# Compressed-branch convolution of a two-layer hybrid decoder step: from fp32 products to three rounded products over pairs of batches, with pages on two queues

**Profiler page.** The page is one execution under the profiler, slowest core; times in us unless marked ns, Lnnn a source line. Parts: engine busy times, 40 slices in busy tenths (PEclk is TensorE's granted clock), DMA queues, the critical chain, the costliest instruction groups (busy, mean ns, idle before and its releaser), DMA issues.

```text
span 3930.0 us, 63547 instructions
## 1 busy us (share of the span) xinstructions
PE 3455.5 (88%) x22410; PEld 3081.9 (78%) x22410; DVE 1667.3 (42%) x2523; ACT 1065.8 (27%) x1219; POOL 797.1 (20%) x1515
## 2 busy tenths in 40 slices
PE   6798799766989999999977978997668999999998
PEld 4565588545989999999955656885458999999998
DVE  4676411353433333344456663113534333333444
ACT  2011211132333333333321112111413333333333
POOL 2666322133010000000026662221320000000000
PEclk8788799887999999999977887997879999999999
DMA  4123344456334444444322234444563444444443
GB/s 166 65 107 149 129 130 133 143 168 223 147 133 166 149 170 151 158 162 160 119 115 85 86 149 142 131 133 142 185 212 128 150 151 168 151 163 157 154 167 131
DMA packets 111173, 572.77 MB, mean 146 GB/s; under 512 B 16498, under 2 KB 55571, under 8 KB 85587
## 3 DMA queue, kind: packets, MB, share of 16 engines
q1 hardware_dynamic: 67378, 456.22, 31.7%
q0 software_dynamic: 32160, 104.62, 8.5%
q10 hardware_dynamic: 11520, 10.49, 0.8%
HBM read 563.73 MB, written 24.18 MB: 150 GB/s over the span
## 4 chain that ended last, share of the span: by engine, by line
PEld 23%; PE 9%; DVE 6%; issue 4%; DVEq 2%; POOLq 2%; DMA 1%; PEldq 1%; ACT 1%; SPq 1%; ACTq 0%; POOL 0%
PEld banks L907 21%; DVE arena L316 4%; PE banks L907 3%; PEld banks L704 2%; PE banks L594 1%; POOLq L462 1%; DVEq L330 1%; PE banks L555 1%; PE banks L704 1%; PE banks L674 1%; PE banks L607 0%; DVE arena L1200 0%; DVEq L355 0%; POOLq L463 0%; DMA arena<-in_win_k 0%
## 5 line engine op out<-in xcount | busy, mean ns | idle before, releaser
L907 PE MATMUL banks<-normed_hi,weights_hi 128*128 128x288 f32 x4736 | 1411.9, 298 | 83.1 <-POOL normed_lo L486 34.1
L907 PE MATMUL banks<-normed_lo,weights_hi 128*128 128x288 f32 x4736 | 1400.0, 296 | 0.0
L907 PE MATMUL banks<-normed_hi,weights_lo 128*128 128x288 f32 x4736 | 1395.3, 295 | 0.0
L1200 DVE TENSOR_TENSOR weights_lo<-weight_slots,weights_hi 128x2048 fp32r<-128x2048 f32 x296 | 680.7, 2300 | 1144.9 <-ACTq L1125 1144.9
L907 PEld LDWEIGHTS banks<-normed_hi,weights_hi 128*128 128x128 f32 x4736 | 890.4, 188 | 95.4 <-issue 91.2
L907 PEld LDWEIGHTS banks<-normed_hi,weights_lo 128*128 128x128 f32 x4736 | 894.7, 189 | 0.0
L907 PEld LDWEIGHTS banks<-normed_lo,weights_hi 128*128 128x128 f32 x4736 | 892.0, 188 | 0.6
L1122 ACT ACTIVATE weights_hi<-weight_slots 128x2048 fp32r<-128x2048 f32 x296 | 566.9, 1915 | 1175.4 <-PE banks L907 1173.8
L704 PE MATMUL banks<-arena,weight_slots 128*128 128x256 f32 x2048 | 455.7, 384 | 17.7 <-DMA arena<-in_cache_cmp 17.7
L704 PEld LDWEIGHTS banks<-arena,weight_slots 128*128 128x128 f32 x2048 | 393.5, 193 | 77.0 <-issue 11.9
L316 DVE TENSOR_TENSOR arena<-arena 128x192 f32<-128x192 f32 (+5 forms) x800 | 424.2, 551 | 44.9
(11 more groups left out here) (261 smaller groups left out, 2364.3 us busy)
## 6 DMA issues: line engine op xcount, KB each, us to landing
weight_slots<-in_w_gu SPq DMA_DIRECT2D x88, 2048.0 KB, 7.8
weight_slots<-in_w_down SPq DMA_DIRECT2D x44, 2048.0 KB, 7.8
arena<-in_cache_cmp POOLq DMA_DIRECT2D x256, 256.0 KB, 2.9
weight_slots<-in_w_in SPq DMA_DIRECT2D x28, 2048.0 KB, 7.8
weight_slots<-in_w_out SPq DMA_DIRECT2D x16, 2048.0 KB, 7.9
arena<-in_cache_slc_k SPq DMA_DIRECT2D x128, 128.0 KB, 2.5
arena<-in_cache_slc_k POOLq DMA_DIRECT2D x128, 128.0 KB, 3.0
out_win_kept<-in_win_rows SPq DMA_DIRECT2D x2, 8128.0 KB
```

Source lines behind the costliest of these rows:

```text
L907: mm = pe.matmul(out, wt[:, hf, col], x[:, rhs + c, :], start=begin and c == 0 and i == 0, stop=hf == 1 and c == k - 1 and i == 2, skip_gr ...
L1200: return dve.tensor_tensor(out, a, b, op)
```

**Starting point.**

| | us |
|---|---|
| median of 3 runs (3928.36 to 3929.25) | 3929.11 |
| the profiled execution's own time | 3932.81 |
| its span, first to last instruction | 3930.0 |
| PE busy / DVE busy / ACT busy / POOL busy | 3455.5 / 1667.3 / 1065.8 / 797.1 |

**Reference program.**

```python
def compress(rows, w1, b1, w2):
    bsz, length = rows.shape[:2]
    n_chunk = length // CMP_STRIDE
    c = rows[:, :n_chunk * CMP_STRIDE].reshape(bsz, n_chunk, CMP_STRIDE, N_KV_HEADS, HEAD_DIM)
    c = c.transpose(0, 1, 3, 2, 4).reshape(bsz, n_chunk, N_KV_HEADS, CMP_STRIDE * HEAD_DIM)
    half = CMP_STRIDE * HEAD_DIM
    h = c[:, :-1] @ w1[:half] + c[:, 1:] @ w1[half:] + b1
    return jax.nn.gelu(h) @ w2
```

**Patch.** What it does, part by part:

- The 8 batches become 8 units: units 0 to 3 are the key halves of batch pairs, units 4 to 7 the value halves. A unit has 16 steps ("taps"; each has a tap of the first half of a window and one of the second). In a step ACT rounds 512 columns of the raw pages to `conv_high`, DVE subtracts for `conv_low`, both in rings of four, and PE runs 6 matmuls (L794) of 508 columns that accumulate in one bank. The halves are added in PSUM, so DVE's shift and add are gone; ACT's gelu reads the bank.
- w1 is split too: ACT rounds a quarter at a time, DVE subtracts, for keys at the stage's start, for values during units 3 and 4 (SP reloads the values' w1 over the keys').
- Pages are 128 KB (keys or values), half of them from SP's queue and half from POOL's, without a loop; four page numbers are loaded at a time. Units 0 and 1 load before the GLU gate ends.
- The prompt's convolution is swapped (L729): 64 columns of `projected` are held, the tap's 128 columns are streamed, and even and odd taps go to the two column halves of the array; a matmul with the unit matrix folds them (L739).
- Some of the new tiles lie over the constant tables, which SP reloads after the last w2 matmul (`tables_back`).
- The drains for `gu_done`, `down_done` and `kgroup_done` are gone; the waits count `split_used` and `kring_free` instead.

```diff
+    LRB = over(at[2], "conv_low_b", [P, 2, 512])
+    CWT = over(0, "conv_weights", [P, 2, 2, 16, HD])
...
+            def conv_pages(eng, u, groups, sem):
+                k, pr = divmod(u, 4)
+                for e in range(2):
+                    for g0 in groups:
+                        at_ = (2 * pr + e) * NPG + g0
+                        _, pages = nc.values_load_multi_w_load_instructions(PG[0:1, at_:at_ + 4], engines=[eng.engine],
+                                                                            min_val=0, max_val=159)
+                        for g, page in enumerate(pages):
+                            o = 8192 * (u % 2) + 4096 * e + 256 * (g0 + g)
+                            eng.dma_start(AR[:, o:o + 256], T["cache_cmp"][bass.ds((lay * 160 + page) * 2 + k, 1)]
+                                          .rearrange("a p x -> p (a x)")).then_inc(S[f"raw{u % 2}_{sem}"], 16)
...
+                for u in range(2, 8):
+                    if u == 5:
+                        for q in range(4):
+                            sp.wait_ge(S["conv_taps"], 48 + 4 * q + 4)
...
+                    sp.wait_ge(S["raw_used"], u - 1)
+                    conv_pages(sp, u, (0, 8), "full")
                 slot_load(J_OUT, slot(0), row("w_out", lay * 8))
-
-                sp.wait_ge(S["cache0_used"], 5)
-                sp.wait_ge(S["cache1_used"], 5)
+                sp.wait_ge(S["w2_done"], 10)
+                sp.dma_start(CT[:, at[2]:at[2] + 2048], T["consts"][:, at[2]:at[2] + 2048]).then_inc(S["tables_back"], 16)
+
+                sp.wait_ge(S["raw_used"], 8)
...
+                        pe.wait_ge(S["conv_lo"], n + 1)
+                        for hf in range(2):
+                            hi, lo = (x.rearrange("p (b x) -> p b x", b=2)[:, :, 2 * hf:2 * hf + CW]
+                                      for x in (HRG[:, n % 4, :], low_ring(n)))
+                            wh, wl = (CWT[:, hf, r, i, :] for r in range(2))
+                            for w, x in ((wh, hi), (wl, hi), (wh, lo)):
+                                mm = pe.matmul(acc, w, x, start=i == hf == 0 and x is hi and w is wh,
+                                               stop=i == 15 and hf == 1 and x is lo)
+                        mm.then_inc(S["conv_taps"], 1)
...
-                    if hf == e == 1:
-                        pe.drain().then_inc(S["kgroup_done"], 1)
...
-                        pe.drain().then_inc(S["gu_done"], 1)
...
-                    pe.drain().then_inc(S["down_done"], 1)
...
+                        if n >= 4:
+                            act.wait_ge(S["conv_taps"], n - 3)
+                        act.activation(HRG[:, n % 4, :].rearrange("p (g x) -> p g x", x=16), RAW[u % 2][:, :, i, :], ACT.Copy)\
+                            .then_inc(S["conv_hi"], 1)
...
-                    act.wait_ge(S["gu_done"], p + 1)
+                    act.wait_ge(S["split_used"], U_GU + 4 * p + 4)
...
+                        dve.wait_ge(S["conv_hi"], n + 1)
+                        tt(low_ring(n).rearrange("p (g x) -> p g x", x=16), RAW[u % 2][:, :, i, :],
+                           HRG[:, n % 4, :].bitcast(F32).rearrange("p (g x) -> p g x", x=16), ALU.subtract).then_inc(S["conv_lo"], 1)
...
+                        if i == 12 + late_ and u < 5:
+                            ck_var(u)
+                        if i == 13 + late_ and u < 5:
+                            ck_norm(u)
+                    dve.drain().then_inc(S["raw_used"], 1)
...
                 def gate(p, m):
                     dve.wait_ge(S["silu_ready"], p + 1)
+                    dve.wait_ge(S["split_used"], U_GU + 4 * p + 6)
```

More of the change, by code:

```diff
@@ L118, in sb, with over @@
         return stack.enter_context(nc.sbuf_tensor(name, shape, dt))
+    def over(skip, name, shape):
+        with ExitStack() as under:
+            if skip:
+                under.enter_context(nc.sbuf_tensor(name + "_before", [P, skip], F32))
+            return under.enter_context(nc.sbuf_tensor(name, shape, F32R))
+    LRB = over(at[2], "conv_low_b", [P, 2, 512])
     CT = sb("consts", [P, at[-1]])
@@ L154, in build @@
     ARENA = 17800
+    LRA = over(16384, "conv_low_a", [P, 2, 512])
     AR = sb("arena", [P, ARENA])
@@ L488, in _ @@
                 for n, v in [("params_in", 16), ("ssm_in", 64), ("gate_w_in", 16), ("w2_in", 16), ("states_out", 16),
-                             ("kv_out", 16), ("tie_in", 16), ("cache0_full", 1024), ("cache1_full", 1024)] \
+                             ("kv_out", 16), ("tie_in", 16), ("w1_in", 32), ("tables_back", 16)] \
+                        + [(f"w1_more{q}", 16) for q in range(4)] \
+                        + [(f"raw{i}_{w}", 1024) for i in range(2) for w in ("full", "more")] \
                         + [(f"kset{e}_more", 512) for e in range(2)] + [(f"vbuf{i}_more", 320) for i in range(2)]:
@@ L679, in second @@
-                def second(k, item):
-                    pe.wait_ge(S["hid_ready"], 2 * item + k + 1)
-                    pe.wait_ge(S["ck_evac"], 2 * item + k + 1)
-                    if k == 0:
-                        mm = pe.matmul(bank(2)[:, 0:CW], W2[:, 0, :], HID[0], start=True, stop=True)
-                    else:
-                        for h in range(2):
-                            mm = pe.matmul(bank(3)[0:NCMP, 128 * h:128 * h + 128], HID[1][:, NCMP * h:NCMP * h + NCMP],
-                                           W2[:, 1, :], start=True, stop=True)
-                    mm.then_inc(S["w2_done"], 1)
@@ L715, in _ @@
-                second(1, NB)
-                ck_sum(NB)
+                        if k == 1 and l % 16 == 0:
+                            pe.wait_ge(full[l // 16], 16 * (J_W1 // 2 + 1))
+                        o = 64 * (l % 2)
+                        at_ = (T_KC + 2 * k) * TOK + l
+                        mm = pe.matmul(bank(6 + k)[o:o + 64, 0:HD],
+                                       PJ[:, :, :].rearrange("p m t -> p (m t)")[:, at_:at_ + 16 * 63 + 1:16],
+                                       W1[k][l // 16][:, l % 16, :], start=l < 2, stop=l >= 30, tile_position=(0, o))
@@ new lines, in _, with fold, second_k @@
+                    mm.then_inc(S["prompt_conv"], 1)
+                def fold():
+                    for k in range(2):
+                        pe.wait_ge(S["prompt_kept"], k + 1)
+                        for o in range(2):
+                            mm = pe.matmul(bank(6 + k)[:, 256:320], c_hb[:, HD * k:HD * k + HD], ident[:, 64 * o:64 * o + 64],
+                                           start=o == 0, stop=o == 1)
+                        mm.then_inc(S["prompt_folded"], 1)
+                def second_k(m):
+                    pe.wait_ge(S["hid_ready"], m + 2 if m else 1)
+                    pe.wait_ge(S["ck_evac"], m)
+                    w = 2 * CW if m else 2 * NCMP_P
+                    pe.matmul(bank(2)[:, 0:w], W2[:, 0, :], HID[0][:, 0:w], start=True, stop=True).then_inc(S["w2_done"], 1)
@@ new lines, in second_v, with ck_sum @@
+                def second_v(m):
+                    pe.wait_ge(S["hid_ready"], m + 6 if m else 2)
+                    pe.wait_ge(S["cv_evac"], m)
+                    w = NCMP if m else NCMP_P
+                    for x in range(4 if m else 2):
+                        mm = pe.matmul(bank(3)[0:w, 128 * x:128 * x + 128], HID[1][:, w * x:w * x + w], W2[:, 1, :],
+                                       start=True, stop=True)
+                    mm.then_inc(S["w2_done"], 1)
+                def ck_sum(m):
+                    w = 2 * CW if m else 2 * NCMP_P
+                    pe.wait_ge(S["ckn_sq"], m + 1)
+                    pe.matmul(bank(4)[:, 0:w], ones, SQ[:, :, :].rearrange("p a b -> p (a b)")[:, 0:w],
+                              start=True, stop=True).then_inc(S["ckn_stat"], 1)
@@ new lines, in squares, with ck_root @@
+                def squares(m):
+                    w = 2 * CW if m else 2 * NCMP_P
+                    act.wait_ge(S["ck_evac"], m + 1)
+                    act.wait_ge(S["ck_normed"], m)
+                    act.activation(SQ[:, :, :].rearrange("p a b -> p (a b)")[:, 0:w],
+                                   ubuf[:, CW + 2 * CW * (m - 1):CW + 2 * CW * m] if m else ubuf[:, 0:w], ACT.Square)\
+                        .then_inc(S["ckn_sq"], 1)
+                def ck_root(m):
+                    w = 2 * CW if m else 2 * NCMP_P
+                    norm_root(act, "ckn", m + 1, *(x[:, :, :].rearrange("p a b -> p (a b)")[:, 0:w] for x in (NV, NR)))
```

287 lines of the change are left out of this document (169 added, 118 removed).

**Effect.** The edit saved 3.5% of the run time.

| | before | after |
|---|---|---|
| median of four runs, us | 3928.74 (3926.75 to 3929.25) | 3791.05 (3787.89 to 3792.55) |
| ratio to before, 95% interval | 1 | 0.9649 (0.9633 to 0.9666) |
| profiled execution, its own time, us | 3932.8 | 3790.41 |
| its span, us | 3930.0 | 3788.5 |
| mean granted clock of the span | 0.918 | 0.921 |

A forecast was written before the change was run, and what follows sets the result against it. It took PE to bound the convolution, with POOL's page loop a near second, and drains to cost gate and up time. Per layer -71.8 + 2 - 20, twice, gave -180 us: 3750 us, range 3700 to 3840.

The forecast's parts named there:

- prompt, swapped: Prompt's convolution, 64 matmuls of 128 columns: 15 us a layer, 13.7 if column halves overlap, 27.5 as the other end.
- values' w1 "just in time": Prompt's convolution: the values' w1 comes on SP behind 32 page transfers and was taken as just in time.
- start, PE idle: Before the first tap: ACT splits all four weight quarters first, leaving PE idle 6 us a layer.
- 768 products: Convolution taps: 768 matmuls of 508 columns a layer at 216 ns each, 166 us (163 to 180).
- side matmuls: Convolution stage: second matmul and norm sum per key unit, value matmuls per value unit, 11 in fp32, 10 us.
- norm bunching: After tap 13 of four key units, DVE's norm operations delay the next subtraction: 1.5 us each, 6 us (0 to 10).
- Pages: nothing to charge: Convolution units: 4 MB of pages take 18 to 23 us against 21 to 24 available; charged nothing, dear end 12 us.
- After the stage: Behind the convolution: w_out and tables go ahead of the window keys on SP, +2 us a layer (-3 to +6).
- Counts for drains: Mainly gate and up pair ends: counted waits replace drains, 21 times 0.92 us, -20 us a layer (-15 to -22).
- POOL slowed by DVE: Rival, convolution: DVE's subtractions hold up POOL's page transfers, 34 us a layer, giving 3820 to 3840 us; chance 0.10.
- The low clock in the convolution: Rival: taps run at a granted clock of 0.50, 159 us more a layer, 4068 us; chance 0.03.
- The drains are not the gaps: Rival, gate and up: the loop itself costs the 0.9 us, so counts give nothing, 3790 us; chance 0.07.

The follow-up runs named there:

- the run with the earlier transfer: Changed kernel with SP issuing the values' first weights after the first unit's pages instead of the second's: 3767.42 us.
- The one-queue run: Changed kernel with the second page queue undone, SP issuing all 32 pages of a unit and POOL none: 3874.99 us.

**Why the prediction was right or wrong.**

The time lies inside the stated range, but the range was not drawn for what happened: its upper end stood at 3840 to take in two rivals, and neither came. The products came at the dear end of their term, two late transfers stand in no term and in no end, and the remaining terms gave some 4 us a layer back. Its terms for the convolution of a layer, beside the rows of layer 0 after:

| term | forecast, us | measured, us | from |
|---|---|---|---|
| prompt, swapped | 15 | 12.3 | 6.12 + 6.18 |
| values' w1 "just in time" | 0 | 7.5 | the wait of 7.48 |
| start, PE idle | 6 | 5.4 | the wait of 5.39 |
| low clock at the start | 3 | 1.7 | eight steps, 3.53 in all, less 8 x 0.233 |
| 768 products | 166 | 179 | 768 x 0.233 |
| side matmuls | 10 | 11.5 | at each place, the two steps less twice 0.233 |
| norm bunching | 6 | 4.9 | 1.3 in three units, 1.0 in the fourth |
| return of the values' w1 | 0 | 6.2 | 4.96 less 0.233, and 1.4 at the low clock |
| sum | 206 | 228.5 | (465.20 to 692.65 and one step: 227.7) |

- **Products: the term was mis-sized, 13 us a layer.** The prediction chose 216 ns between 212 and 235, because the fp32 rows pay little above their columns, and called the 13 ns at 288 columns perhaps a floor. They were a share: the nearest row of the same kind, 133 ns at 288, would have given 235 in proportion, and the step is 233. The formula that the prediction took from the Trainium skill's "TensorE: Matmul & The Clock Gate", section "Back-to-back issue gap", led to the same place as the choice did; the steps of these rounded products lie above it, by 9 ns at 256 columns and 14 at 508 in one run. That section of the Trainium skill gives the formula for a single matmul by itself, and for a stream of weight loads and matmuls some 131 ns at 512 columns, which the prediction left out; the 228 ns at 508 here are far above that too.
- **"The values' w1 comes on SP behind 32 page transfers; I take it as just in time": wrong, 7.5 us a layer of itself and about 10 with the clock**, as the run with the earlier transfer showed. The prediction's own 15 us a unit for SP's pages make 30 for two units; that they begin only behind the last gate weights on the same queue (the pages start at 442.18 us after the change, the prompt's matmuls at 465.20) was not worked out.
- **The return of those weights was not in the sum at all: 6.2 us a layer.** It is the wait that the change adds, on the queue that also carries the pages, with ACT waiting in front of its taps. The prediction listed SP's waits behind the stage and not the one within it.
- **Pages: nothing to charge, right, and near its limit.** ACT waits for no page in the stage. The one-queue run shows what the cover is worth.
- **Start, bunching, side matmuls, prompt:** right to 3 us. The column halves overlap fully. Norm bunching was forecast as 1.5 us for each of four units and is 1.0 to 1.3, by the mechanism named: spreading the norm took it out.
- **After the stage: +2 against -1.5.** The window keys did come later, as forecast: the last group starts 27.0 us after the last product (719.67 less 692.65) where it was 25.5 (767.72 less 742.26). Whether the whole part became cheaper or dearer is not shown, since its layers differ by up to 4.5 us from one another. That SP's order bounds this place was right, and larger than the prediction thought: the window keys first are worth 6 us a layer.
- **Counts for drains: -20 against -19.1** (-19.3 with the counts alone), 19 of it in the gate and up stage, 584.9 to 566.1 us from its first start to that of the down projection; the down projection itself takes as long as before. The right term.
- **Rivals.** POOL slowed by DVE: no; all 256 transfers on POOL took 536 to 545 ns beside the subtractions. In the Trainium skill, "SBUF — State Buffer", section "SBUF: two separate sides", a POOL transfer is slowed fivefold beside a DVE copy; the operations here are subtractions of two operands, so that price for copies is not tried by these rows. The low clock in the convolution: no, 0.98. The drains are not the gaps: no. The rival's 3790 is near the time that came, but by another way.
- **Signs named ahead.** "PE waits at unit ends for pages" did not come; the stage was not 206; the products were not 216. Taps of 1.40 us are PE's own step, six times 0.233, and not that of ACT and DVE; DVE was busy for 0.56 of the stage and not two thirds. Two of the three misses are transfers late on SP; they stand in PE's rows as DMA once, and as DVE the other time.
- **Sums.** The dear ends as listed add up to 51.5 us a layer and not 48, and 4 MB in 15 us is 280 GB/s by the 128 KB of the earlier trace rows and not 271. Neither moves the forecast.

**What to carry to other kernels.**

Where a change adds transfers to a queue, write that queue's program down in order with a time for each entry, and ask of each one when its reader stands in front of it: both late transfers here were visible in the order, before any measurement. Size a new matmul by the nearest row of the same kind and scale it by columns, unless a row at another width speaks for a fixed part. And count a wait of PE with what it runs slowly afterwards: here 7.5 us of waiting cost 10.

**What the runs showed of the hardware.**

- A rounded product costs 0.437 ns a column and some 6 ns, at a granted clock of 1.00: 118, 146, 175 and 228 ns at 256, 320, 384 and 508 columns, and 5 ns more where the 508 lie in two runs. A side matmul in fp32 adds 0.85 us for four passes of 508 columns, 0.42 ns a column and pass.
- Neither the order of the weights nor page transfers beside it (a DMA share of 0.88 or none) change that step.
- Two column halves of 64 overlap fully: 32 fp32 matmuls of 128 columns took 6.12 us, 191 ns each, at the low clock; in the run with the earlier weights, 64 of them took 9.36 us, the second half of it at 1.00.
- The fences on PE at pair ends cost 19 us a layer, 0.9 us each, and waits on counts in their place cost nothing that can be seen: gate and up keep 3902 matmuls in 520 us.
